# Two blocks of a network in one kernel: norms worked in two parts of the tokens, and another order of weight blocks

### What does this kernel compute?

```python
def first_block(x, ...):                    # rmsnorm(x, g) = x * rsqrt(mean(x*x) + 1e-6) * g
    for layer in range(2):
        h = rmsnorm(x, norm_mix_g[layer])               # n1, n3
        ...                                             # layer 0: Fourier and conv heads, then @ w_out_ab
        x = x + y                                       # layer 1: pooling
        h = rmsnorm(x, norm_ffn_g[layer])               # n2, n4
        x = x + (silu(h @ w_gate) * (h @ w_up)) @ w_down    # 2816 hidden
    return rmsnorm(x, final_g)                          # n5

def second_block(x, c, ctx, c_ctx, ...):
    for i in range(2):
        sh1, sc1, g1, sh2, sc2, g2 = split(silu(c) @ w_ada[i] + b_ada[i], 6)
        hx, hc = x * (1 + sc1) + sh1, ctx * (1 + csc1) + csh1
        ax, ac = attention(hx, hc)                      # 0: windowed (A), 1: differential (B)
        x = layer_norm(alpha * x + g1 * ax, ln1_g[i], ln1_b[i])            # l1, l3
        fx = square(relu((x * (1 + sc2) + sh2) @ w1)) @ w2                 # 4096 hidden
        x = layer_norm(alpha * x + g2 * fx, ln2_g[i], ln2_b[i])            # l2, l4
        # layer 0 does the same to ctx, so that l1 and l2 cover 768 tokens
    return x
```

### What does the change do?

All norms but n1, n3 and n4 are worked in two parts. n2, n5, l3 and l4 take tokens 0 to 255 and then 256 to 511; l1 and l2 take the 512 tokens and then the 256 of context. The last products before such a norm are also done one part after the other, and the norm's sums stand among the other part's products. The first products behind it take the first part of all eight tiles, then the second; behind n5 the order is half, context, half. In both SwiGLU stages the gate and up blocks come ahead of the first two modulation blocks; the first up block has a place of its own in the arena. GpSimd takes over the residual behind n5. TensorE's loop over the four steps of attention B is unrolled.

```diff
+BY_HALVES, BY_SOURCE = [(0, HALF_T), (HALF_T, HALF_T)], [(0, T), (T, C)]
+PART_COLS = {"n2": BY_HALVES, "n5": BY_HALVES, "l1": BY_SOURCE, "l2": BY_SOURCE, "l3": BY_HALVES, "l4": BY_HALVES}
+KV_PARTS = ((0, HALF_T, 0), (T, C, 1), (HALF_T, HALF_T, 0))
...
+def in_stream(b):
+    for first in B_FF:
+        if 0 <= b - first < 4:
+            return first + (b - first + 2) % 4
+    return b
...
# pool: the first up block's own place; n5's residual
+                pool.tensor_scalar(u0hi[:, part], u0[:, part], 1.0, 1.0, ALU.mult, ALU.mult).then_inc(sem("w_hi"), 1)
...
+            pool.wait_ge(*when("n5_kept", 1))
+            for i in range(KT):
+                pool.tensor_tensor(X[:, i, 0:T], X[:, i, 0:T], rstd[:, 0:T], ALU.mult).then_inc(sem("n5_x"), 1)
+            split_block(B_WQA + 2)
+            for i in range(KT):
...
# pe: the norm among the other part's products
+            def norm_of_first(name, x_ready, first, second, then):
+                pe.wait_ge(*when(x_ready, first))
+                part_means(name, 0)
+                then(0)
+                part_means_back(name, 0)
+                then(1)
+                part_sums(name, 0, range(0, 4))
+                then(2)
+                part_sums(name, 0, range(4, 8))
+                pe.wait_ge(*when(x_ready, second))
+                part_means(name, 1)
+                part_back(name, 0)
+                part_means_back(name, 1)
+            def norm_of_second(name, k):
+                if k == 3:
+                    part_sums(name, 1, range(0, 4))
+                if k == KT - 1:
+                    part_sums(name, 1, range(4, 8))
+                    part_back(name, 1)
...
+            last_tiles("woA", B_WOA, (1, 3, 5, 7), 1, T, C, (4,))
+            norm_of_first("l1", "woA_evac", 8, 12, lambda n: last_tiles("woA", B_WOA, (1, 3, 5, 7), 1, T, C, (5 + n,)))
...
+            woB_second(4)
+            norm_of_first("l3", "woB_evac", 8, 12, lambda n: woB_second(5 + n))
...
-            norm_squares("n2", X_ONLY)
+            wout_half(0, (4, 5))
+            part_sums("n2", 0, range(0, 4))
+            wout_half(0, (6, 7))
+            wout_half(1, (4, 5))
+            part_sums("n2", 0, range(4, 8))
+            wout_half(1, (6, 7))
+            part_back("n2", 0)
+            part_sums("n2", 1, range(0, 4))
...
-                for e in range(2):
-                    ada(B0 + e, e)
-                columns(f"{name}_up", [(SPLITS[b], b) for b in (B0 + 2, B0 + 3)], X_ONLY, banks[0:4], ready)
+                if f == 0:
+                    first_up(name, B0)
+                else:
+                    columns(f"{name}_up", [(SPLITS[b], b) for b in (B0, B0 + 1)], X_ONLY, banks[0:4], ready)
+                for e in range(2):
+                    ada(B0 + 2 + e, e)
...
-            with pe.Fori(0, 4) as st:
+            for st in range(4):
...
# dve: a layer norm behind its centring; the second part is centred between the first part's tiles
+            def layernorm(name, use, second):
+                part_inverse(name, 0)
+                dve.wait_ge(*when(f"{name}_d", KT))
+                dve.wait_ge(*when(f"{name}_rstd", 1))
+                for k in range(KT + 2):
+                    if k < KT:
+                        part_input(name, 0, k, use, 0)
+                    if k >= 2:
+                        part_lo(name, 0, k - 2, use, 0)
+                    if k < KT:
+                        centred_part(name, 1, (k,))
+                part_kept(name, 0)
+                part_inverse(name, 1)
...
+                part_kept(name, 1)
```

More of the change, by code:

```diff
@@ L170, in build @@
         norms = ["n1", "n2", "n3", "n4", "n5", "l1", "l2", "l3", "l4"]
-        tiles = {n: KT for n in norms}
+        parts = {n: len(PART_COLS.get(n, (0,))) for n in norms}
+        tiles = {n: KT * parts[n] for n in norms}
         share("sq", tiles)
         share("sum", tiles)
[L174 to L179, removed]
+        share("std", parts)
+        share("inv", {n: parts[n] for n in norms if n != "n3"})
+        share("rstd", parts)
+        share("part", {n: 2 for n in norms[5:]})
+        share("parts", {n: 2 for n in norms[5:]})
+        share("kept", {n: 1 if n == "n5" else 2 for n in norms[4:8]})
         for late, early in (("oB_small", "cd"), ("oB_t", "cy"), ("oB_sq", "csq"), ("oB_ms", "cmu"), ("oB_n", "crstd"),
@@ L421, in _ @@
             last = B_WOUT + 3
[L422 to L425, removed]
+            load_run(RING, last)
             sp.wait_ge(*when("y_done", HEADS_A))
@@ L430, in _ @@
                 sp.dma_start(w9[:, part], ins["stream"][last, :, part]).then_inc(sem(f"raw{last % RING}{half}"), 16)
[L431 to L450, removed]
+            sp.wait_ge(*when("z_done", HEADS_A))
+            for half in range(2):
+                part = slice(half * HALF, (half + 1) * HALF)
+                sp.wait_ge(*when("w_split", SPLITS[U0 - RING] + half + 1))
+                sp.dma_start(u0[:, part], ins["stream"][in_stream(U0), :, part]).then_inc(sem(f"raw{U0 % RING}{half}"), 16)
+            load_run(last + 1, U0)
+            own = (U0 + 4 + RING - 1) // RING * RING
+            load_run(U0 + 1, own)
+            again = B_FF[1] // RING * RING
+            load_rounds(own, again)
+            own = (B_FF[1] + 4 + RING - 1) // RING * RING
+            load_run(again, own)
+            load_rounds(own, N_BLOCKS // RING * RING)
+            load_run(N_BLOCKS // RING * RING, N_BLOCKS)
+            for p, (c0, n) in enumerate(PART_COLS["l4"]):
+                for h in range(2):
+                    sp.wait_ge(*when("l4_res", KT * p + 4 * h + 4))
+                    sp.dma_start(out[:, 4 * h:4 * h + 4, c0:c0 + n], X[:, 4 * h:4 * h + 4, c0:c0 + n]).then_inc(sem("stored"), 16)
+            sp.wait_ge(*when("stored", 64))
         @block.gpsimd
@@ L485, in split_swiglu @@
                 B0 = B_FF[f]
-                for b in (B0 + 2, B0 + 3):
-                    split_block(b)
+                for half in range(2):
+                    split(B0 % RING, half, 16 * (B0 // RING) + 16, SPLITS[B0 + (f == 0)] + half + 1)
+                if f:
+                    split_block(B0 + 1)
                 with pool.Fori(0, FF_IT // 3) as p:
@@ L641, in norm_squares, with part_sums @@
                 spread(RSTD[name], cols, inv).then_inc(sem(f"{name}_rstd"), 1)
-            def layernorm(name, cols, x_ready, x_before):
+            def part_sums(name, p, tiles):
+                c0, n = PART_COLS[name][p]
+                pe.wait_ge(*when(f"{name}_sq", p * KT + tiles[-1] + 1))
+                for k in tiles:
+                    for q in range(4):
+                        a = c0 + q * n // 4
+                        mm = pe.matmul(ps[32 * q:32 * q + 32, PART_BANK[name][p], 0:n // 4], ones[:, 0:32], tmp[:, k % 4, a:a + n // 4],
+                                       start=(k == 0), stop=(k == KT - 1), skip_group_check=True)
+                    mm.then_inc(sem(f"{name}_sum"), 1)
@@ new lines, in part_back, with part_means @@
+            def part_back(name, p):
+                n = PART_COLS[name][p][1] // 4
+                pe.wait_ge(*when(f"{name}_inv", p + 1))
+                for q in range(4):
+                    mm = pe.matmul(ps[:, PART_BANK[name][p], q * n:(q + 1) * n], ident[:, 32 * q:32 * q + 1].to_broadcast([P, P]),
+                                   part_of(inv, name, p), start=True, stop=True, skip_group_check=True)
+                mm.then_inc(sem(f"{name}_rstd"), 1)
+            def part_means(name, p):
+                c0, n = PART_COLS[name][p]
@@ new lines, in down_half @@
+            def down_half(name, at, slot, p, m):
+                i, nth = FF_IT - 1, 8 * p + m
+                c0, n = PART_COLS["n5"][p]
+                if m % 4 == 0:
+                    pe.wait_ge(*when("w_split", SPLITS[at] + m // 4 + 1))
+                pe.wait_ge(*when(f"{name}_dfree", 8 * i + 8 + (nth - 1 if nth < 2 else max(0, nth - 5))))
+                for k in range(2):
+                    mm = product([ps[:, LAST_DOWN[nth % 6], 0:n]], [(c0, n)], at, m // 4 * HALF + k * 512 + m % 4 * P, h_rhs(slot), k, 2)
+                mm.then_inc(sem("w_used" if p and m % 4 == 3 else f"{name}_down"), 1)
@@ new lines, in last_down @@
+            def last_down(name, at, slot):
+                pe.wait_ge(*when(f"{name}_h", 2 * FF_IT))
+                for m in range(6):
+                    down_half(name, at, slot, 0, m)
+                part_sums("n5", 0, range(0, 4))
+                for m in (6, 7):
+                    down_half(name, at, slot, 0, m)
+                for m in (0, 1):
+                    down_half(name, at, slot, 1, m)
+                part_sums("n5", 0, range(4, 8))
+                for m in range(2, 6):
+                    down_half(name, at, slot, 1, m)
+                part_back("n5", 0)
+                part_sums("n5", 1, range(0, 4))
+                for m in (6, 7):
+                    down_half(name, at, slot, 1, m)
@@ L914, in _ @@
```

(128 more changed lines are left out.)

542 lines of the change are left out of this document (399 added, 143 removed).

### What did one profiled run look like?

How to read it: one execution, slowest core, us unless ns; L and a number is a source line. 1 busy time by engine, 2 the same in 40 slices (tenths; PEclk the granted TensorE clock), 3 DMA queues, 4 the chain that set the end, 5 groups by cost and what they waited for, 6 DMA issues and landing times.

```text
span 2846.2 us, 39295 instructions
## 1 busy us (share of the span) xinstructions
PE 2670.6 (94%) x14668; PEld 2147.4 (75%) x14668; DVE 1271.7 (45%) x1904; ACT 663.0 (23%) x1255; POOL 1335.5 (47%) x862
## 2 busy tenths in 40 slices
PE   7989999989999989889989999999879998899997
PEld 6667777767777768666868888888667876778886
DVE  6941222262222244444354444444666554455545
ACT  2221000031000023566131100000445543211112
POOL 6356555535555554133545444433353311676661
PEclk9999999999999999899989999999999998999998
DMA  5124444434444432000111111121101100223331
GB/s 189 45 82 154 142 147 147 142 115 137 145 144 140 142 117 67 23 1 1 47 43 60 59 59 59 59 66 59 38 30 44 44 29 23 78 93 96 96 95 53
DMA packets 67369, 235.57 MB, mean 83 GB/s; under 512 B 8144, under 2 KB 9552, under 8 KB 67152
## 3 DMA queue, kind: packets, MB, share of 16 engines
q1 hardware_dynamic: 65792, 233.64, 25.5%
q10 hardware_dynamic: 1488, 0.69, 0.1%
HBM read 232.21 MB, written 2.10 MB: 82 GB/s over the span
## 4 chain that ended last, share of the span: by engine, by line
PE 84%; DVE 7%; issue 4%; ACT 2%; POOL 2%; DMA 1%; DVEq 0%; SPq 0%; ACTq 0%; POOLq 0%
PE ps L589 65%; PE ps L1083 2%; PE ps L1055 2%; PE ps L780 2%; PE ps L982 2%; PE ps L744 2%; PE ps L968 1%; PE ps L1105 1%; POOL X L566 1%; PE ps L708 1%; DVE X L1952 1%; DVE Alo L1572 1%; DMA raw<-in_stream 1%; DVE tmp L1565 1%; PE ps L789 1%
## 5 line engine op out<-in xcount | busy, mean ns | idle before, releaser
L460 POOL TENSOR_SCALAR whi<-raw 128x1024 fp32r<-128x1024 f32 x332 | 364.4, 1098 | 1188.6 <-DMA raw<-in_stream 1188.4
L462 POOL TENSOR_TENSOR wlo<-raw,whi 128x1024 fp32r<-128x1024 f32 x332 | 813.7, 2451 | 27.7
L589 PE MATMUL ps<-Ahi,whi 128*128 128x512 f32 (+1 forms) x2128 | 727.5, 373 | 37.4 <-DVE Alo L1572 17.2
L589 PE MATMUL ps<-Alo,whi 128*128 128x512 f32 (+1 forms) x2128 | 719.5, 369 | 0.0
L589 PE MATMUL ps<-Ahi,wlo 128*128 128x512 f32 (+1 forms) x2128 | 719.0, 369 | 0.0
L589 PEld LDWEIGHTS ps<-Ahi,whi 128*128 128x128 f32 x2128 | 375.4, 190 | 129.7 <-issue 22.5
L589 PEld LDWEIGHTS ps<-Ahi,wlo 128*128 128x128 f32 x2128 | 375.0, 190 | 68.2
L589 PEld LDWEIGHTS ps<-Alo,whi 128*128 128x128 f32 x2128 | 375.3, 190 | 66.4 <-issue 0.7
L589 PE MATMUL ps<-hhi,whi 128*128 128x512 f32 x1120 | 376.1, 373 | 19.1 <-DVE X L1952 18.2
L589 PE MATMUL ps<-hhi,wlo 128*128 128x512 f32 x1120 | 372.7, 370 | 0.0
L589 PE MATMUL ps<-hlo,whi 128*128 128x512 f32 x1120 | 370.3, 367 | 0.0
(11 more groups left out here) (267 smaller groups left out, 2839.4 us busy)
## 6 DMA issues: line engine op xcount, KB each, us to landing
raw<-in_stream SPq DMA_DIRECT2D x428, 512.0 KB, 3.8
X<-in_xT SPq DMA_DIRECT2D x2, 1024.0 KB, 6.5
arena<-in_dft SPq DMA_DIRECT2D x1, 2048.0 KB, 16.7
out_xT<-X SPq DMA_DIRECT2D x2, 1024.0 KB, 4.3
X<-in_ctxT SPq DMA_DIRECT2D x1, 1024.0 KB, 19.1
w<-in_stream SPq DMA_DIRECT2D x2, 512.0 KB, 4.3
vec<-in_vec SPq DMA_DIRECT2D x1, 364.5 KB, 7.5
arena<-in_fmap SPq DMA_DIRECT2D x1, 256.0 KB, 12.2
```

The costliest lines, as they stand in the source:

```text
L460: pool.tensor_scalar(whi[:, s, part], raw[:, s, part], 1.0, 1.0, ALU.mult, ALU.mult).then_inc(sem("w_hi"), 1)
L462: pool.tensor_tensor(wlo[:, s, part], raw[:, s, part], whi[:, s, part], ALU.subtract).then_inc(sem("w_split"), 1)
L589: mm = pe.matmul(dst[c], w[:, b % RING, off:off + P], rhs(k, part, c0, n), start=(k == 0 and w is whi and part == 0), stop=(k == kn - 1 an ...
```

### How fast was the old version?

| what | value |
|---|---|
| median of 3 runs | 2850.11 us |
| profiled execution: its time / its span | 2848.06 us / 2846.2 us |
| TensorE matmul busy | 2670.6 us (94%) |
| TensorE weight load busy | 2147.4 us (75%) |
| VectorE busy | 1271.7 us (45%) |
| ScalarE busy | 663.0 us (23%) |
| GpSimd busy | 1335.5 us (47%) |
| mean granted TensorE clock | 0.97 |
| chain that ended last: TensorE / VectorE / issue / GpSimd | 84% / 7% / 4% / 2% |
| start to start of 128x512 products in a run, at full clock | 0.23 us |
| start to start of 128x256 products in a run, at full clock | 0.12 us |

### What did the forecast say?

It took the six norms' stops, 118.0 us filled by a serial chain over all tokens, as the time to win back; 14 + 6 + 16 + 5 - 6 = 35 us gave 2815 us, range 2797 to 2835.

### What happened to the run time?

Change in run time: +1.2%.

The kernel after takes 2882.76 us (median of 4 runs, 2878.68 to 2884.6) against 2849.11 us before (4 runs). The ratio is 1.0116, with a 95% interval of 1.0104 to 1.0129: 33.7 us slower. The profiled execution took 2882.78 us, with a span of 2880.8 us.

A forecast was written before the change was run, and what follows sets the result against it.

The forecast's parts named there:

- the weight block no longer waiting behind the modulation's: At n2, named as part of the gain of 14 us forecast for n2 and n5 together.
- 6 were forecast to be gained: At l3, four second-half tiles (about 11 us) cover the norm's chain, then VectorE sets the pace; gain about 6 us.
- three instructions of about 0.47 us: VectorE in l3's first pass: input, remainder and the other part's centring per tile, 11 us where the products need 6.
- the forecast's pace of VectorE: At l3, VectorE's three instructions per tile set the first pass at 11 us, against 6 us of products.
- 8 us each for l1 and l2: At l1 and l2, a 15 us first pass, the root some 10 us sooner, part given back; gain 8 us each.
- 5 us for the tail: At the last norm, a 24.4 us tail that keeps the second part's whole chain; gain 5 us.
- 14 were forecast: At n2 and n5, about 8 us of chain meets 3 to 5 us of products; 31.2 us becomes about 17.
- the 18.1 us stop: First of the six norm stops, from the last full-rate product to the next main product, filled by a serial chain.
- The lengths of the stops: At the six norms: 18.1, 13.1, 24.2, 22.0 and 16.2 us and a 24.4 us tail, 118.0 us in all.
- about 430 forecast: Extra 128x256 products from halving, at 0.01 us each over the halves of a wide one: 5 us of cost.
- about 20 forecast: About 20 us more GpSimd work, named in the strongest way to slower.
- The sentence on the way to slower: Longer VectorE passes and more GpSimd work delay ring weight splits and attention A's scaling, losing 40 us: 2856 us; slower 0.07.

### Why was the prediction wrong?

It forecast 2815 us, 2797 to 2835, faster with a chance of 0.88. The kernel took 2882.76 us against 2849.11: slower by 33.7 us. The main cause is that the change moved work which had been hiding other waits, and the two largest single pieces are the new order of the weight blocks, which gave back 12.3 us of the 33.7 when it was undone, and l3 in halves, which gave back 12.2 us when l3 was made whole. In a kernel whose weights pass through three slots, the norm's stop was also the time in which weights were loaded and split. Five places are told here, each shown by undoing it or by leaving it alone in the kernel.

**The order of the weight blocks: 12 to 14 us.** The forecast counted the new order as a gain, "the weight block no longer waiting behind the modulation's". That step failed. The new order alone, put into the kernel before, made it 13.8 us slower (2862.78 us); taken out of the kernel after, it gave back 12.3 us (7.8 us at the two SwiGLU entries by the trace, and the rest behind them, where the code is the same). With the old order the two modulation blocks come first. Their products take about 1.0 us for a block and run during the norm, so their slots go to later blocks while the norm still runs. Gate and up are in use for about 24 us, until the first products end. With them first, the second modulation block and the next gate block can only be loaded then. With the order alone TensorE began the first products of the first SwiGLU stage 9.2 us earlier (188.29 us for 197.51), and the next run began 35.8 us behind that start, not 24.45: a stall with DMA 0.98 busy, ended by a 6.7 us load and a 2.35 us split. The run behind the stall took 12.54 us and not 11.11, at a granted clock of 0.88. That is a net loss of 3.6 us. In the second stage only 6.6 us were won ahead and 12.6 us were lost in the stall, and the run behind it took 14.06 us at a clock of 0.78: a net loss of 8.8 us.

**Three tiles that end together behind n5: 8.8 us.** The forecast put no price on the new order of attention A's key and value products. Before, the value product over 768 tokens ran while ScalarE and VectorE evacuated and rotated the keys. Interleaved with the keys, it ended with them, and TensorE waited 9.9 us for the rotation. With the value product put back behind the keys and all else left, the wait was 2.7 us and the kernel 8.8 us faster.

**l3 in halves: 7 to 12 us lost where 6 were forecast to be gained.** With l3 alone made whole the kernel took 2870.61 us, 12.2 us less than after (its runs spread over 10.6 us), and 118.15 us from the products ahead of l3 to the steady MLP, as before (118.1), where the kernel after takes 127.2. (In two other kernels that keep l3 in halves the stretch was 6.6 and 6.9 us longer than with l3 whole.) The traces divide the 9.1 us. The products ahead took 48.8 us and not 43.5: the first half's sums (2.4 us) now stand among them, and halves cost 0.01 us each; what the rest is was not tried. From there to the end of the first MLP product it is 30.7 us for 29.4. Taking the first half's chain out of this stretch shortened nothing: the second half's chain stands in it, and VectorE's passes grew. Then the residual of GpSimd, which waits for both parts, ended 15.7 us behind the first MLP product and not 13.2, and the first steady runs took 47.7 us for 45.2. That the residual and not another wait did this last part was not tried alone.

Here are VectorE's instructions in l3's first pass (start, length, engine, line), and then GpSimd's in the same microseconds. `X` is the centring of the other part, `tmp` the next input, and `Alo` its remainder; GpSimd makes the two parts of a weight block, `whi` and `wlo`:

```profile
2481.21 0.41 DVE L1939 SCALAR_TENSOR_TENSOR X<-ps,X 128x256 f32<-128x256 f32 x1
2481.55 0.47 DVE L1946 SCALAR_TENSOR_TENSOR tmp<-X,s,ps 128x256 f32<-128x256 f32 x1
2481.94 1.86 DVE L1952 SCALAR_TENSOR_TENSOR Alo<-tmp,s,Ahi 128x256 fp32r<-128x256 f32 x1
2483.72 0.41 DVE L1939 SCALAR_TENSOR_TENSOR X<-ps,X 128x256 f32<-128x256 f32 x1
2484.05 0.47 DVE L1946 SCALAR_TENSOR_TENSOR tmp<-X,s,ps 128x256 f32<-128x256 f32 x1
2484.44 0.53 DVE L1952 SCALAR_TENSOR_TENSOR Alo<-tmp,s,Ahi 128x256 fp32r<-128x256 f32 x1
2484.89 0.41 DVE L1939 SCALAR_TENSOR_TENSOR X<-ps,X 128x256 f32<-128x256 f32 x1
2485.23 0.47 DVE L1946 SCALAR_TENSOR_TENSOR tmp<-X,s,ps 128x256 f32<-128x256 f32 x1
2485.62 1.87 DVE L1952 SCALAR_TENSOR_TENSOR Alo<-tmp,s,Ahi 128x256 fp32r<-128x256 f32 x1
```

```profile
2479.98 1.04 POOL L519 TENSOR_SCALAR whi<-raw 128x1024 fp32r<-128x1024 f32 x1 [0.99 <-DMA raw<-in_stream]
2481.10 2.41 POOL L521 TENSOR_TENSOR wlo<-raw,whi 128x1024 fp32r<-128x1024 f32 x1
2483.48 1.21 POOL L519 TENSOR_SCALAR whi<-raw 128x1024 fp32r<-128x1024 f32 x1
2484.78 2.42 POOL L521 TENSOR_TENSOR wlo<-raw,whi 128x1024 fp32r<-128x1024 f32 x1
```

Per tile the forecast had "three instructions of about 0.47 us", which holds for most. But the `Alo` instruction reads two operands from SBUF and none from PSUM, and where it starts inside an instruction of GpSimd it ends 0.28 us behind that one's end, be it a `whi` or a `wlo`: the first and the third above take 1.86 and 1.87 us, and the second, which starts 0.25 us ahead of the end of a `whi`, takes 0.53 us. In l3 before the change GpSimd had nothing to split (idle from 2454.4 to 2471.5 us) and all eight took 0.74 us for 512 tokens. For l3 the forecast's pace of VectorE left this wait out.

**l1, l2 and l4: 2 us lost where 21 were forecast to be gained.** The forecast had 8 us each for l1 and l2 and 5 us for the tail. With all four layer norms whole the traces show that parts gained 1.6 us at l1, lost 1.7 us at l2, and lost 2.2 us in the tail. A part's chain is hardly shorter than the whole's. In l1 it is 22.2 us from the first part's last product to the first product behind the norm, against 24.2 us for all tokens before, since each step (mean sent back, root, reciprocal, spread) costs its round trip and some of them wait in TensorE's queue behind a tile of 3.07 us. What the other part's products cover is then paid once more by its own chain. That this is the reason is read from the traces; no run tried it alone.

**n2 and n5: 5.6 us lost where 14 were forecast.** With the order, the value product and the layer norms undone, these halves remained (with the unrolled loop and GpSimd's residual behind n5), and the kernel took 2854.51 us against 2848.92. At n2 the 18.1 us stop was not the norm's alone: before the change its chain ended with a load and splits of gate and up, and with the order alone changed the first products already began 9.2 us sooner. With the halves alone TensorE waited up to 12.6 us for the splits of gate and up, so the first products began at 198.57 us, for 197.51 before, and the half-wide products, with the second half's sums among them, took 28.9 us for 24.5. At n5 nothing came of it either. The first products behind the norm began 6.5 us sooner than the shift alone would have it (1055.73 us for 1056.49, 5.7 us late), and then stood for VectorE, whose first four `Alo` instructions took 2.06, 2.40, 0.86 and 1.75 us beside GpSimd's splits. The shift against the kernel before was 5.7 us ahead of n5 (683.16 for 677.45 us) and 4.9 us behind (1092.88 for 1087.97).

**What held, and which step failed first.** The lengths of the stops were read rightly. Half products do start 0.12 us apart, and they add 408 products, for about 430 forecast. GpSimd's busy time grew by 19 us, for about 20 forecast, and its residual behind n5 shows no stall, since the shift does not grow across n5 in the kernel with n2 and n5 alone in halves. The sentence on the way to slower named the right place, weight splits held up in the ring, and was given 0.07 with 2856 us (2815 and 40 are 2855), but it had another cause: longer VectorE passes and more GpSimd work. In the stall GpSimd had been idle for 37 us, waiting for a load, because gate and up were still in use. The step that failed first was to count the norm's stops as pure loss, from engine times and their chain alone, without asking which loads, splits and rotations were using them. The engine times showed it: in the stop at n2 GpSimd was busy for 11.71 of 18.1 us and DMA for 0.67 of the time, and at n5 GpSimd for 12.77 of 13.1 us.

The four undone parts sum to more than the loss (12.3, 8.8 and 15.7 us, with 5.6 us left of n2 and n5, are 42.4 us for 33.7), so they are not quite additive; each is uncertain by some 2 to 4 us by the spread of its runs. Single traces vary as well: behind the first SwiGLU entry the shift was 7.7, 6.5, 4.3 and 5.8 us in four kernels that are the same up to there.

### What carries over to other kernels?

Before a stall is filled, list what runs in it: loads into a short ring, their conversion, the evacuation of the tiles ahead. If it ends later than the stall, filling the stall moves the wait and adds the cost of the pieces. In a short ring like this one, the block that is used fastest goes first; a block that is held for a long product belongs behind it. And the order of tiles decides what covers an evacuation: tiles that are interleaved all end at once.

### What did the runs show of the hardware?

VectorE waits for GpSimd on some instructions. The `Alo` instruction, with two operands from SBUF, takes 0.47 us for 256 tokens and 0.74 us for 512 when it does not start inside an instruction of GpSimd. In the eight traces 37 of those for 256 tokens began inside a GpSimd instruction on a weight block, and each ended 0.27 to 0.29 us behind its end, so that it took up to 2.40 us; this holds for `wlo`, which reads two operands, and for `whi`, which reads one. Ten for 512 tokens began inside a `wlo` and ended 0.55 us behind it. That is why the eight of l1 averaged 1.04 us: six took 0.74 us and two took 1.97 and 1.87 us. The centring and the input instruction, which read one operand from PSUM, stay at 0.41 and 0.47 us in the same microseconds. The Trainium skill, page "SBUF — State Buffer", section "SBUF: two separate sides", says that the two engines share one port pair as an exclusive lock, held for a whole instruction, and that a VectorE instruction with two SBUF inputs needs it against a GpSimd instruction that reads SBUF; by that rule, this trace agrees, 1.87 us against 0.47 us. So putting VectorE's work beside the products also puts it beside the splits that feed them.

Halving the tokens of a VectorE instruction leaves 64% of its time, not 50%: the `Alo` instruction took 0.474 us for 256 tokens and 0.740 us for 512 in l1 before the change. The Trainium skill, page "VectorE: DVE Perf Modes", section "The TRN2 errata — SBUF-src ops pay a fixed extra latency per instruction", states a fixed cost for each instruction that reads from SBUF; these two numbers agree with a fixed part of about 0.2 us (twice 0.474 less 0.740). How much of it is the latency that the page means, no run here shows.
